# The next norm's mean square from sums of x^2, x·u and u^2 in a two-block fp32r kernel on one core

## The chip, the core and the metric

The kernel runs on one core of a Trainium2 chip. The metric is the device time of one execution in microseconds. The engines are named as the profile names them: PE (matmuls), PEld (PE's weight loads), DVE (VectorE), ACT (ScalarE), POOL (GpSimd) and SP, which only issues transfers here. Each runs its own list of instructions in order; semaphores are the only order between them.

## The reference

Two layers (a mixer and an MLP, each between a norm ahead and a norm behind), and a second block with convolution and attention. 512 tokens, 1024 features, fp32. What the change touches is the residual stream and its norms:

```python
for l in range(DEPTH):                     # DEPTH = 2
    h = rms_norm(x, g_pre_mix[l]) * (1 + sc_mix) + sh_mix
    y = mixer(h, ...)                      # its last step: [h_m, a] @ w_out
    x = x + gt_mix * rms_norm(y, g_post_mix[l])
    h = rms_norm(x, g_pre_mlp[l]) * (1 + sc_mlp) + sh_mlp
    f = square(relu(h @ w_ff1[l])) @ w_ff2[l]
    x = x + gt_mlp * rms_norm(f, g_post_mlp[l])
# second block, first line
h = rms_norm(x, pre_g) * (1 + sc) + sh
...
def rms_norm(x, g): return x * rsqrt(mean(x * x) + 1e-6) * g
```

## The kernel before

**Layout.** Everything is [128 features x 512 tokens], so that a full activation is 8 tiles (`x[n]`, `y[n]`, `h_hi[n]`, `h_lo[n]`). The sum over features is taken by a matmul with a matrix of ones, which also leaves it in all 128 partitions of one PSUM bank (there are 8).

**GEMMs.** Each product is three fp32r matmuls (`three`, L571 to L573): w_lo with h_hi, w_hi with h_lo, w_hi with h_hi. A weight block is 512 rows x 512 columns in two pieces of 128 x 1024. SP issues a piece's DMA into `w_raw` (4 pieces), ACT rounds it to `w_hi` (L1043), POOL subtracts to `w_lo` (L2122); there are two blocks of split weights (`HL` = 2). `weight_plan` fixes the order of all blocks, and between many of them a piece for the small products of the modulation ("gemv", L541). On each engine `feed.need` and `feed.prefetch` set at which point of its program it does its part of the next block. A group of a GEMM has four output tiles; for K = 1024 it takes two blocks, k 0 to 3 for all four tiles, then k 4 to 7, tile after tile, 12 matmuls each. So the first 48 matmuls of a GEMM need h 0 to 3 and then on one by one, and the second block needs h 4 to 7 and the second block's weights.

**The junction.** Four times the output y of one GEMM (w_out of a mixer, or down3, the last quarter of the MLP, whose tiles are added to y by DVE, L1857) becomes the input h of the next: mix0 to mlp0, mlp0 to mix1, mix1 to mlp1, mlp1 to second. In the program:

- while y's tiles come out, ACT squares each (`square_of`, L1112) and POOL adds the square to `ssum` (`add_square`, L2154); after the eighth, PE sums over partitions (`finish_square`, L655);
- ACT loads the table for Ln and Exp (L1106) and makes rstd (L1084, L1087);
- DVE makes the new x in 16 passes (`residual`: L1656, y·g·rstd in place, and L1650, the old x added). In the mixer the old x is read back from DRAM into `x_old` while w_out runs;
- ACT squares each new x (`mean_square`, L1101), POOL adds the even ones (L2144), PE sums (L646 and L644), ACT makes the second rstd;
- DVE and ACT make h (`modulate`): DVE x·s·rstd (L1641), ACT h_hi (L1117), DVE h_lo (L1631), one tile after the other.

```python
def residual(c, tiles, ready, g, old):
...
    for n in range(DT):
...
        dve.e.scalar_tensor_tensor(tiles[n][:, :], tiles[n][:, :], g[:, n:n + 1], rstd[:, :], ALU.mult, ...
        if n:
            add_old(n - 1)
    add_old(DT - 1)
```

## Time and profile before

| | us |
|---|---|
| median of 3 runs | 2661.18 (2659.67 to 2664.2) |
| the profiled execution | 2671.69 |
| its span, first to last instruction | 2670.1 |
| PE busy in it | 2423.8 |
| mean granted TensorE clock | 0.943 of full |
| the four stretches from a last matmul to h's first | 108.9 |

The span is that of one execution; all rows come from it. In the groups of rows a time has the form "start, duration" for the timeline; in brackets at a row's end stand the engine's idle time ahead of it and the instruction that ended that. "x2" is two instructions shown as one row.

### The profile page before, as it was taken

To read this page: it belongs to the slowest core of one execution; us is meant where nothing else is said; L and a number is where in the kernel's file an instruction comes from. 1 tells how busy PE (TensorE), PEld (TensorE's weight loads), DVE (VectorE), ACT (ScalarE), POOL (GpSimd) and SP (SyncE) were. 2 spreads that over 40 slices of the span, in tenths; PEclk is the share of its full clock that TensorE was granted. 3 is DMA by queue.
4 is the path that set the end of the run, shared out by engine and by line. 5 is a ranking of instruction groups with operands and counts; after the bars stand their busy time and mean duration, and the time that the engine had idled before them with its cause. 6 is when DMAs were issued, how large, how long until landed. Compare 5 with 4: busy or idle time off the path is not lost.

```text
span 2670.1 us, 28692 instructions
## 1 busy us (share of the span) xinstructions
PE 2423.8 (91%) x11181; PEld 1855.1 (69%) x11181; DVE 1001.9 (38%) x1872; ACT 1008.6 (38%) x1651; POOL 1116.2 (42%) x616
## 2 busy tenths in 40 slices
PE   5999879899999989987989999987997888999997
PEld 2777647577777758764756777775786666888886
DVE  1678852131112169985213111215211582203322
ACT  2335564333223232556434331324222573322223
POOL 1347724433434534872443343452432322444443
PEclk7999989899999989998989999998998998999998
DMA  6544301244453333220123343332222111343331
GB/s 208 197 158 150 103 1 48 95 158 158 165 178 131 95 96 91 87 69 7 48 95 107 130 135 134 102 88 87 64 63 62 48 25 33 102 129 100 89 101 48
DMA packets 166678, 265.72 MB, mean 100 GB/s; under 512 B 28304, under 2 KB 52368, under 8 KB 166544
## 3 DMA queue, kind: packets, MB, share of 16 engines
q1 hardware_dynamic: 158192, 249.54, 29.5%
q10 hardware_dynamic: 8352, 14.35, 1.6%
q8 instruction: 89, 1.46, 0.2%
q14 instruction: 45, 0.37, 0.0%
HBM read 255.46 MB, written 8.39 MB: 99 GB/s over the span
## 4 chain that ended last, share of the span: by engine, by line
PE 77%; DVE 10%; ACT 6%; POOL 3%; issue 2%; DMA 1%; SPq 0%; DVEq 0%; ACTq 0%
PE bank L571 23%; PE bank L573 22%; PE bank L572 22%; DVE bank L1751 3%; DVE acc L1777 2%; PE bank L541 2%; DVE y L1656 1%; POOL w_lo L2122 1%; PE bank L860 1%; PE bank L699 1%; POOL conv_acc L2168 1%; PE bank L846 1%; DVE x_all L1650 1%; PE bank L553 1%; PE bank L836 1%
## 5 line engine op out<-in xcount | busy, mean ns | idle before, releaser
L2122 POOL TENSOR_TENSOR w_lo<-w_raw,w_hi 128x1024 fp32r<-128x1024 f32 x344 | 815.1, 2392 | 1057.5 <-ACT w_hi L1043 1057.0
L571 PE MATMUL bank<-h_hi,w_lo 128*128 128x512 f32 x1728 | 699.1, 405 | 67.0 <-POOL w_lo L2122 39.1
L572 PE MATMUL bank<-h_lo,w_hi 128*128 128x512 f32 x1728 | 681.1, 394 | 0.0
L573 PE MATMUL bank<-h_hi,w_hi 128*128 128x512 f32 x1728 | 681.0, 394 | 0.0
L1043 ACT ACTIVATE w_hi<-w_raw 128x1024 fp32r<-128x1024 f32 x344 | 341.6, 1040 | 840.0 <-PE bank L573 813.0
L571 PEld LDWEIGHTS bank<-h_hi,w_lo 128*128 128x128 f32 x1728 | 328.7, 190 | 191.4 <-issue 115.3
L573 PEld LDWEIGHTS bank<-h_hi,w_hi 128*128 128x128 f32 x1728 | 329.2, 191 | 71.4
L572 PEld LDWEIGHTS bank<-h_lo,w_hi 128*128 128x128 f32 x1728 | 329.9, 191 | 66.3 <-issue 3.1
L1751 DVE SCALAR_TENSOR_TENSOR bank<-a_pad,params,bank 128x512 f32<-128x512 f32 x406 | 275.8, 748 | 1.9
L571 PE MATMUL bank<-f_hi,w_lo 128*128 128x512 f32 x512 | 202.2, 395 | 7.7 <-DVE columns L1596 7.7
L573 PE MATMUL bank<-f_hi,w_hi 128*128 128x512 f32 x512 | 200.2, 391 | 0.0
L572 PE MATMUL bank<-f_lo,w_hi 128*128 128x512 f32 x512 | 199.9, 391 | 0.0
L1846 DVE SCALAR_TENSOR_TENSOR bank<-bank,tmp 128x512 f32<-128x512 f32 x64 | 44.7, 699 | 311.1 <-ACT tmp L1344 311.1
L571 PEld LDWEIGHTS bank<-f_hi,w_lo 128*128 128x128 f32 x512 | 96.4, 188 | 38.4 <-issue 10.1
L1857 DVE TENSOR_TENSOR y<-y,bank 128x512 f32<-128x512 f32 x48 | 33.0, 687 | 239.0 <-PE bank L573 239.0
L573 PEld LDWEIGHTS bank<-f_hi,w_hi 128*128 128x128 f32 x512 | 96.5, 188 | 20.6
L572 PEld LDWEIGHTS bank<-f_lo,w_hi 128*128 128x128 f32 x512 | 96.4, 188 | 19.4
L2168 POOL TENSOR_TENSOR conv_acc<-conv_acc,tap_product 128x512 f32<-128x512 f32 x60 | 78.0, 1299 | 68.9 <-ACT tap_product L1215 68.9
L1656 DVE SCALAR_TENSOR_TENSOR y<-y,columns,tmp 128x512 f32<-128x512 f32 x32 | 31.6, 996 | 181.8 <-ACT tmp L1087 181.8
L2278 POOL TENSOR_TENSOR bias<-toeplitz,mask 128x256 f32<-128x256 f32 x48 | 34.9, 746 | 126.7 <-DMA toeplitz<-in_rpb_padded 70.2
L1777 DVE SCALAR_TENSOR_TENSOR acc<-x_m_f,params,acc 128x511 f32<-128x511 f32 (+2 forms) x48 | 75.8, 1579 | 25.7 <-ACT acc L1245 24.6
L541 PE MATMUL bank<-w_raw,columns 128*32 128x512 f32 x480 | 69.4, 654 | 7.9 <-DMA w_raw<-in_w_ada 7.0
(287 smaller groups left out, 3235.0 us busy)
## 6 DMA issues: line engine op xcount, KB each, us to landing
w_raw<-in_w_ff SPq DMA_DIRECT2D x128, 512.0 KB, 4.3
w_raw<-in_w_in SPq DMA_DIRECT2D x112, 512.0 KB, 3.7
w_raw<-in_w_ada SPq DMA_DIRECT2D x96, 512.0 KB, 4.7
w_raw<-in_w_in SPq DMA_DIRECT2D x64, 256.0 KB, 3.1
w_raw<-in_w_out SPq DMA_DIRECT2D x32, 512.0 KB, 3.8
w_raw<-in_w_mod SPq DMA_DIRECT2D x24, 512.0 KB, 5.6
x_spill<-x_all ACTq DMA_DIRECT2D x3, 2048.0 KB, 10.6
x_old<-x_spill ACTq DMA_DIRECT2D x2, 2048.0 KB, 9.2
```

Of the source, the lines that this page charges most:

```text
L541: m = pe.e.matmul(ps[32 * j:32 * j + 32, :], cact[:, c0 + 4 * kh + j:c0 + 4 * kh + j + 32], raw[s][:, 512 * k:512 * k + 512], start=kh == ...
L571: pe.e.matmul(ps, w_lo[t][:, c0:c0 + P], hi, start=first, stop=False, skip_group_check=True)
L572: pe.e.matmul(ps, w_hi[t][:, c0:c0 + P], lo, start=False, stop=False, skip_group_check=True)
L573: return pe.e.matmul(ps, w_hi[t][:, c0:c0 + P], hi, start=False, stop=last, skip_group_check=True)
L1043: act.e.activation(w_hi[t][:, place], raw[s][:, 0:size], ACT.Copy).then_inc(w_hi_ready.mark(p), 1)
L1656: dve.e.scalar_tensor_tensor(tiles[n][:, :], tiles[n][:, :], g[:, n:n + 1], rstd[:, :], ALU.mult, ALU.mult).then_inc(res_prod.mark(c, n), 1)
L1751: m = dve.e.scalar_tensor_tensor(conv_acc[i][:, :] if last else acc, src, w, acc, ALU.mult, ALU.add)
L1777: dve.e.scalar_tensor_tensor(acc[:, back:], xf[:, 0:T - back], w, acc[:, back:], ALU.mult, ALU.add).then_inc(conv4.mark(l, n, k), 1)
L1846: dve.e.scalar_tensor_tensor(ps, ps, 0.0, t1, ALU.max, ALU.mult).then_inc(up_sq.mark(l, q, n), 1)
L2122: pool.e.tensor_tensor(w_lo[t][:, place], raw[s][:, 0:size], w_hi[t][:, place].bitcast(F32), ALU.subtract).then_inc(raw_free[s], 1)
L2168: pool.e.tensor_tensor(conv_acc[i][:, :], conv_acc[i][:, :], tap_prod[:, :], ALU.add).then_inc(pool_tap.mark(l, i, k), 1)
L2278: pool.e.tensor_tensor(bias[t][:, v, :].rearrange("p (k b) -> p k b", k=ROWS), src, mask[:, v, :].rearrange("p (k b) -> p k b", k=ROWS), A ...
```

## The change

The mean square of the new x is not taken from the new x any more. With u = y·g (g the gate's and the post norm's gain, a column) and r1 the rstd of y, the new x is x + r1·u, so

sum(new x^2) = sum(x^2) + 2·r1·sum(x·u) + r1^2·sum(u^2).

sum(x^2) is `x_sum`, carried from junction to junction and kept over the mixer in DRAM beside x (`sum_spill`). The other two are gathered while y's tiles come out.

- ACT: `square_of` also squares y·g (L1159 of the new kernel). Eight squares per junction more, and the eight squares of the new x less.
- DVE: per tile of y one product y·g·x (`add_xu`, L1744), its add (L1748), the add of u's square (`add_uu`, L1734). At mix to mlp four of the products come ahead of w_out's second group, when `x_old` is back.
- POOL: no adds of squares of the new x; of y's squares seven are added and not eight. The eighth goes to PE.
- PE (`norm_sums`): y^2 in two matmuls, x·u and u^2 in one each. Two of their banks are kept, for r1 and r2, until h is made and only given up after the next GEMM's first group (`sums_free`).
- After the sums: ACT Ln and Exp to r1 (and a copy of it to SBUF), its part of the next block of weights, then Ln and Exp to r2; DVE five passes from the sums to `x_sum`. Then DVE makes x and h in one loop (`next_norm`): x 0, x 1, then for each n the product for h n, x n+2, h_lo n.
- The columns of gains (`gate_columns`, `scale_columns`) are made ahead of the last group rather than at the junction. Behind mix0's first norm ACT copies `x_sum` (L1144).

```diff
+AFTER = {"mix0": "mlp0", "mlp0": "mix1", "mix1": "mlp1", "mlp1": "second"}
...
+            def norm_sums(c):
+
+                yy = banks.fix(("yy", c), 6, (res_prod, (c, DT - 1)))
+                pe.wait_ge(*sq_added.at(c, "post", DT - 2))
+                pe.e.matmul(yy[:, :], ones[:, :], ssum[:, :], start=True, stop=False)
+                pe.wait_ge(*squared.at(c, "post", DT - 1))
+                pe.e.matmul(yy[:, :], ones[:, :], sq_ring[(DT - 1) % 2][:, :], start=False, stop=True).then_inc(
+                    full.mark("yy", c), 1)
+                uu = banks.fix(("uu", c), 7, (h_tmp, (AFTER[c], DT - 1)))
+                xu = banks.take(("xu", c), (x_new, (c, DT - 1)))
+                pe.wait_ge(*xu_step.at(c, DT - 1, "add"))
+                pe.e.matmul(xu[:, :], ones[:, :], xu_sum[:, :], start=True, stop=True).then_inc(
+                    banks.close(("xu", c)), 1)
+                pe.wait_ge(*uu_added.at(c, DT - 1))
+                pe.e.matmul(uu[:, :], ones[:, :], uu_sum[:, :], start=True, stop=True).then_inc(full.mark("uu", c), 1)
+                feed.prefetch()
+
+            def sums_free(c):
+                for key in ("yy", "uu"):
+                    banks.release((key, BEFORE[c]))
...
+                if gain is not None:
+                    act.wait_ge(*col_step.at(c, 2))
+                    if n > 2:
+                        act.wait_ge(*uu_added.at(c, n - 2))
+                    dst = uu_ring[n % 2] if n else uu_sum
+                    act.e.activation(dst[:, :], tile, ACT.Square, scale=gain[:, n:n + 1]).then_inc(
+                        uu_squared.mark(c, n), 1)
+
+            def finish_norm(c):
+                act.e.preload_act_table_set(LN_EXP)
+                for bank, key, src in (("yy", (c, "post"), banks.of["yy", c]), ("uu", (AFTER[c],), x_sum)):
+                    dst = banks.of[bank, c]
+                    if bank == "yy":
+                        act.wait_ge(*full.at("yy", c))
+                    else:
+                        act.wait_ge(*sum_step.at(c, "sum"))
+                    act.e.activation(dst[:, :], src[:, :], ACT.Ln, bias=eps_col, scale=1.0 / D).then_inc(
+                        rstd_ln.mark(*key), 1)
+                    act.wait_ge(*rstd_ln.at(*key))
+                    if bank == "yy":
+                        act.e.activation(sq_ring[0][:, :], dst[:, :], ACT.Exp, scale=-0.5).then_inc(
+                            rstd_copy.mark(c), 1)
+                    act.e.activation(dst[:, :], dst[:, :], ACT.Exp, scale=-0.5).then_inc(rstd_ready.mark(*key), 1)
+                    if bank == "yy":
+                        feed.prefetch()
...
+            def add_uu(c, n):
+                if n == 0:
+                    return
+                dve.wait_ge(*uu_squared.at(c, n))
+                if n > 1:
+                    dve.wait_ge(*uu_added.at(c, n - 1))
+                dve.e.tensor_tensor(uu_sum[:, :], uu_sum[:, :], uu_ring[n % 2][:, :], ALU.add).then_inc(
+                    uu_added.mark(c, n), 1)
+
+            def add_xu(c, n, ready, gain, old):
+
+                dve.wait_ge(*ready)
+                dve.wait_ge(*col_step.at(c, 2))
+                if n > 1:
+                    dve.wait_ge(*xu_step.at(c, n - 1, "add"))
+                dst = xu_tmp if n else xu_sum
+                dve.e.scalar_tensor_tensor(dst[:, :], y[n][:, :], gain[:, n:n + 1], old, ALU.mult, ALU.mult).then_inc(
+                    xu_step.mark(c, n), 1)
+                if n:
+                    dve.wait_ge(*xu_step.at(c, n))
+                    dve.e.tensor_tensor(xu_sum[:, :], xu_sum[:, :], xu_tmp[:, :], ALU.add).then_inc(
+                        xu_step.mark(c, n, "add"), 1)
+
+            def next_norm(c, gain, old, sum_old, s, sh):
+
+                to = AFTER[c]
+                r1, xu, r2 = banks.of["yy", c], banks.of["xu", c], banks.of["uu", c]
+                v = sum_tmp[:, :]
+                dve.wait_ge(*rstd_copy.at(c))
+                dve.wait_ge(*full.at("uu", c))
+                dve.e.tensor_tensor(v, r2[:, :], sq_ring[0][:, :], ALU.mult).then_inc(sum_step.mark(c, 0), 1)
+                dve.wait_ge(*sum_step.at(c, 0))
+                dve.e.scalar_tensor_tensor(v, xu[:, :], 2.0, v, ALU.mult, ALU.add).then_inc(sum_step.mark(c, 1), 1)
+                dve.wait_ge(*sum_step.at(c, 1))
+                dve.wait_ge(*rstd_ready.at(c, "post"))
+                dve.e.tensor_tensor(v, v, r1[:, :], ALU.mult).then_inc(sum_step.mark(c, 2), 1)
+                dve.wait_ge(*sum_step.at(c, 2))
+                dve.e.tensor_tensor(v, v, sum_old, ALU.add).then_inc(sum_step.mark(c, 3), 1)
+                dve.wait_ge(*sum_step.at(c, 3))
+                dve.e.tensor_scalar(x_sum[:, :], v, 0.0, None, ALU.max).then_inc(sum_step.mark(c, "sum"), 1)
+
+                def new_x(n):
+                    if n:
+                        dve.wait_ge(*x_new.at(c, n - 1))
+                    dve.e.scalar_tensor_tensor(xu[:, :], y[n][:, :], gain[:, n:n + 1], r1[:, :], ALU.mult,
+                                               ALU.mult).then_inc(res_prod.mark(c, n), 1)
+                    dve.wait_ge(*res_prod.at(c, n))
+                    dve.e.tensor_tensor(x[n], xu[:, :], old(n), ALU.add).then_inc(x_new.mark(c, n), 1)
+
+                new_x(0)
+                new_x(1)
+                dve.wait_ge(*rstd_ready.at(to))
+                for n in range(DT):
+                    if n >= 4:
+                        dve.wait_ge(*h_ready.at(to, n - 4))
+                    dve.wait_ge(*x_new.at(c, n))
+                    dve.e.scalar_tensor_tensor(mod_tmp[n % 4][:, :], x[n], s[:, n:n + 1], r2[:, :], ALU.mult,
+                                               ALU.mult).then_inc(h_tmp.mark(to, n), 1)
+                    if n + 2 < DT:
+                        new_x(n + 2)
+                    dve.wait_ge(*h_hi_ready.at(to, n))
+                    dve.e.scalar_tensor_tensor(h_lo[n][:, :], mod_tmp[n % 4][:, :], sh[:, n:n + 1],
+                                               h_hi[n][:, :].bitcast(F32), ALU.add, ALU.subtract).then_inc(
+                        h_ready.mark(to, n), 1)
...
+                def old_x(n):
+                    add_xu(c, n, y_copied.at(c, n), g_mixo[l], x_old[:, n, :])
+
+                def w_out(n):
+                    old_x(n)
+                    add_uu(c, n)
+
+                gemm(f"w_out{l}", 0, 2 * DT, lambda n: add_uu(c, n))
                 dve.wait_ge(*x_back.at(l))
-                residual(c, y, lambda n: y_copied.at(c, n), g_mixo[l], lambda n: x_old[:, n, :])
+                for n in range(4):
+                    old_x(n)
+                gemm(f"w_out{l}", 1, 2 * DT, w_out)
+                dve.wait_ge(*sum_back.at(l))
+                next_norm(c, g_mixo[l], lambda n: x_old[:, n, :], x_sum_old[:, :], s_mlp[l], mod[l][:, 24:32])
                 c = f"mlp{l}"
                 feed.prefetch()
-                modulate(c, s_mlp[l], mod[l][:, 24:32])
...
+                    if q == 3:
+                        add_xu(c, n, y_added.at(c, q, n), g_mlpo[l], x[n])
+                        add_uu(c, n)
...
-                    add_square(c, n)
+                    if n < DT - 1:
+                        add_square(c, n)
```

**Order on DVE, last tile of down3 in layer 0 and what follows.** y_71 to y_78 are the tiles of y, tmp_81 the rstd, columns the gains. Before:

```order
L1857 TENSOR_TENSOR y_77<-y_77,bank 128x512 [waits y_added,bank_full]
L1857 TENSOR_TENSOR y_78<-y_78,bank 128x512 [waits y_added,bank_full]
L1626 TENSOR_TENSOR columns<-columns,params_58 128x8 [waits mod_ready]
L1656 SCALAR_TENSOR_TENSOR y_71<-y_71,columns,tmp_81 128x512 [waits y_added,column_step,rstd_ready]
L1656 SCALAR_TENSOR_TENSOR y_72<-y_72,columns,tmp_81 128x512 [waits y_added]
L1650 TENSOR_TENSOR x_all<-x_all,y_71 128x512 [waits residual_product]
L1656 SCALAR_TENSOR_TENSOR y_73<-y_73,columns,tmp_81 128x512 [waits y_added]
```

After (tmp_85 is the running sum of x·u, tmp_84 that of u^2, tmp_82 and tmp_83 the squares of u by ACT, tmp_81 the value v, tmp_79 the copy of r1):

```order
L2000 TENSOR_TENSOR y_77<-y_77,bank 128x512 [waits bank_full]
L1744 SCALAR_TENSOR_TENSOR xu_tmp<-y_77,columns,x_all 128x512 [waits xu_step,y_added]
L1748 TENSOR_TENSOR tmp_85<-tmp_85,xu_tmp 128x512 [waits xu_step]
L1734 TENSOR_TENSOR tmp_84<-tmp_84,tmp_82 128x512 [waits uu_added,uu_squared]
L2000 TENSOR_TENSOR y_78<-y_78,bank 128x512 [waits bank_full]
L1744 SCALAR_TENSOR_TENSOR xu_tmp<-y_78,columns,x_all 128x512 [waits xu_step,y_added]
L1748 TENSOR_TENSOR tmp_85<-tmp_85,xu_tmp 128x512 [waits xu_step]
L1734 TENSOR_TENSOR tmp_84<-tmp_84,tmp_83 128x512 [waits uu_added,uu_squared]
L1758 TENSOR_TENSOR tmp_81<-bank,tmp_79 128x512 [waits bank_full,rstd_copy]
L1760 SCALAR_TENSOR_TENSOR tmp_81<-bank,tmp_81 128x512 [waits x_sum_step]
L1763 TENSOR_TENSOR tmp_81<-tmp_81,bank 128x512 [waits rstd_ready,x_sum_step]
L1765 TENSOR_TENSOR tmp_81<-tmp_81,x_sum 128x512 [waits x_sum_step]
```

Between the add of y_77 and that of y_78 stand three passes where there were none, and behind y_78's three more and then the five of the sum, ahead of any new x.

**Order on DVE, x and h at the same junction.** Before, the end of x and the start of h:

```order
L1656 SCALAR_TENSOR_TENSOR y_78<-y_78,columns,tmp_81 128x512 [waits y_added]
L1650 TENSOR_TENSOR x_all<-x_all,y_77 128x512 [waits residual_product]
L1650 TENSOR_TENSOR x_all<-x_all,y_78 128x512 [waits residual_product]
L1620 TENSOR_SCALAR columns<-columns 128x8
L1622 TENSOR_TENSOR columns<-columns,params_59 128x8 [waits column_step]
L1641 SCALAR_TENSOR_TENSOR tmp_82<-x_all,columns,tmp_81 128x512 [waits x_new,rstd_ready,column_step]
L1641 SCALAR_TENSOR_TENSOR tmp_83<-x_all,columns,tmp_81 128x512 [waits x_new]
L1631 SCALAR_TENSOR_TENSOR h_lo_95<-tmp_82,columns,h_hi_87 128x512 [waits h_hi_ready]
L1641 SCALAR_TENSOR_TENSOR tmp_84<-x_all,columns,tmp_81 128x512 [waits x_new]
L1631 SCALAR_TENSOR_TENSOR h_lo_96<-tmp_83,columns,h_hi_88 128x512 [waits h_hi_ready]
```

After, from the second x on:

```order
L1772 SCALAR_TENSOR_TENSOR bank<-y_72,columns,bank 128x512 [waits x_new]
L1775 TENSOR_TENSOR x_all<-bank,x_all 128x512 [waits residual_product]
L1784 SCALAR_TENSOR_TENSOR tmp_82<-x_all,columns,bank 128x512 [waits rstd_ready]
L1772 SCALAR_TENSOR_TENSOR bank<-y_73,columns,bank 128x512 [waits x_new]
L1775 TENSOR_TENSOR x_all<-bank,x_all 128x512 [waits residual_product]
L1789 SCALAR_TENSOR_TENSOR h_lo_98<-tmp_82,columns,h_hi_90 128x512 [waits h_hi_ready]
L1784 SCALAR_TENSOR_TENSOR tmp_83<-x_all,columns,bank 128x512
L1772 SCALAR_TENSOR_TENSOR bank<-y_74,columns,bank 128x512 [waits x_new]
L1775 TENSOR_TENSOR x_all<-bank,x_all 128x512 [waits residual_product]
L1789 SCALAR_TENSOR_TENSOR h_lo_99<-tmp_83,columns,h_hi_91 128x512 [waits h_hi_ready]
```

Each tile of h has a tile of x between its two passes, where there was a block of x ahead and a block of h behind.

**Order on ACT, same junction.** Before, from the last square of y on:

```order
L1112 ACTIVATE tmp_80<-y_78 128x512 [waits square_added,y_added]
L1106 ACT_TABLE_LOAD
L1084 ACTIVATE tmp_81<-bank,misc 128x512 [waits bank_full]
L1087 ACTIVATE tmp_81<-tmp_81 128x512 [waits rstd_ln]
L1090 ACT_TABLE_LOAD
L1101 ACTIVATE tmp_86<-x_all 128x512 [waits x_new]
...
L1101 ACTIVATE tmp_80<-x_all 128x512 [waits square_read,x_new]
L1043 ACTIVATE w_hi_54<-w_raw_51 128x1024 [waits w_landed2]
L1043 ACTIVATE w_hi_54<-w_raw_52 128x1024 [waits w_landed3]
L1084 ACTIVATE tmp_81<-bank,misc 128x512 [waits bank_full]
L1087 ACTIVATE tmp_81<-tmp_81 128x512 [waits rstd_ln]
```

After:

```order
L1153 ACTIVATE tmp_80<-y_78 128x512 [waits square_added,y_added]
L1159 ACTIVATE tmp_83<-y_78,columns 128x512 [waits uu_added]
L1163 ACT_TABLE_LOAD
L1170 ACTIVATE bank<-bank,misc 128x512 [waits bank_full]
L1174 ACTIVATE tmp_79<-bank 128x512 [waits rstd_ln]
L1176 ACTIVATE bank<-bank 128x512
L1083 ACTIVATE w_hi_54<-w_raw_51 128x1024 [waits w_landed2]
L1083 ACTIVATE w_hi_54<-w_raw_52 128x1024 [waits w_landed3]
L1170 ACTIVATE bank<-x_sum,misc 128x512 [waits x_sum_step]
L1176 ACTIVATE bank<-bank 128x512 [waits rstd_ln]
```

The rounding of the next block (w_hi_54) stood behind the eight squares of the new x, and stands between the two rstds now; POOL's half of it waits for it as before.

## Rows read from the trace of the kernel before

**Rows 1.** The page, busy us of each engine (share of the span).

```profile
PE 2423.8 (91%) x11181; PEld 1855.1 (69%) x11181; DVE 1001.9 (38%) x1872; ACT 1008.6 (38%) x1651; POOL 1116.2 (42%) x616
```

**Rows 2.** Table of windows, the four junctions: us; busy by engine; clock, DMA, GB/s.

```profile
509.04:536.32 27.28, 11.69 (x13) 3.21 (x13) 14.54 (x20) 12.82 (x18) 5.83 (x4) 0.61 0.00 0
928.40:955.96 27.56, 11.86 (x13) 3.13 (x13) 15.55 (x24) 14.11 (x19) 10.51 (x7) 0.62 0.12 36
...
sum 108.91, PE 46.32 PEld 12.56 DVE 61.52 ACT 53.87 POOL 33.33; mean PE 11.58 PEld 3.14 DVE 15.38 ACT 13.47 POOL 8.33
```

**Rows 3.** Waits of PE: out, line, releaser: us, count, longest.

```profile
PE bank L646 <- ACT tmp L1101: 34.4, 15, 5.6
```

**Rows 4.** Timeline of PE, layer 0's junction A, and one sum in layer 1.

```profile
511.81 2.05 PE L655 MATMUL bank<-tmp,ones 128*128 128x512 f32 x2 [2.78 <-POOL tmp L2154]
...
551.30 0.39 PE L571 MATMUL bank<-h_hi,w_lo 128*128 128x512 f32 x1
...
1797.18 1.10 PE L655 MATMUL bank<-tmp,ones 128*128 128x512 f32 x2 [2.87 <-POOL tmp L2154]
```

**Rows 5.** Timeline of DVE, same junction.

```profile
515.34 1.41 DVE L1656 SCALAR_TENSOR_TENSOR y<-y,columns,tmp 128x512 f32<-128x512 f32 x2 [85.84 <-ACT tmp L1087]
...
533.88 1.41 DVE L1641 SCALAR_TENSOR_TENSOR tmp<-x_all,columns,tmp 128x512 f32<-128x512 f32 x2 [6.32 <-ACT tmp L1087]
...
539.40 0.75 DVE L1631 SCALAR_TENSOR_TENSOR h_lo<-tmp,columns,h_hi 128x512 fp32r<-128x512 f32 x1
...
543.37 1.63 DVE L1631 SCALAR_TENSOR_TENSOR h_lo<-tmp,columns,h_hi 128x512 fp32r<-128x512 f32 x2
```

**Rows 6.** Timeline of ACT, same junction.

```profile
510.35 1.28 ACT L1106 ACT_TABLE_LOAD   x1
513.90 0.69 ACT L1084 ACTIVATE tmp<-bank,misc 128x512 f32<-128x512 f32 x1 [2.27 <-PE bank L655]
514.62 0.63 ACT L1087 ACTIVATE tmp<-tmp 128x512 f32<-128x512 f32 x1
...
544.12 1.99 ACT L1043 ACTIVATE w_hi<-w_raw 128x1024 fp32r<-128x1024 f32 x2
```

**Rows 7.** Timeline of POOL, layer 0, last group of w_out and junction A.

```profile
499.39 4.76 POOL L2122 TENSOR_TENSOR w_lo<-w_raw,w_hi 128x1024 fp32r<-128x1024 f32 x2 [6.12 <-ACT w_hi L1043]
...
507.69 1.29 POOL L2154 TENSOR_TENSOR tmp<-tmp,tmp 128x512 f32<-128x512 f32 x1 [0.84 <-ACT tmp L1112]
...
545.24 4.74 POOL L2122 TENSOR_TENSOR w_lo<-w_raw,w_hi 128x1024 fp32r<-128x1024 f32 x2 [16.28 <-ACT w_hi L1043]
```

**Rows 8.** Timeline of PE, junction B of layer 0: the mark.

```profile
969.86 0.39 PE L571 MATMUL bank<-h_hi,w_lo 128*128 128x512 f32 x1
```

**Rows 9.** Timeline of POOL, last group of down3 in layer 0 and junction B.

```profile
918.75 4.78 POOL L2122 TENSOR_TENSOR w_lo<-w_raw,w_hi 128x1024 fp32r<-128x1024 f32 x2 [4.66 <-ACT w_hi L1043]
...
948.57 4.64 POOL L2122 TENSOR_TENSOR w_lo<-w_raw,w_hi 128x1024 fp32r<-128x1024 f32 x2 [0.27 <-ACT w_hi L1043]
```

**Rows 10.** Passes that meet: POOL's timeline; DVE L1777, ns min/median/max, from 202; DVE's timeline.

```profile
201.10 5.65 POOL L2122 TENSOR_TENSOR w_lo<-w_raw,w_hi 128x1024 fp32r<-128x1024 f32 x2
...
L1777 DVE SCALAR_TENSOR_TENSOR acc<-x_m_f,params,acc x3: 1665/2227/2764, 202.3 to 207.3; 128x511 f32<-128x511 f32 x1, 128x510 f32<-128x510 f32 x1, 128x509 f32<-128x509 f32 x1
...
521.06 1.75 DVE L1656 SCALAR_TENSOR_TENSOR y<-y,columns,tmp 128x512 f32<-128x512 f32 x1
```

**Rows 11.** Groups by form, DVE: count, busy us, mean ns, idle ahead.

```profile
L1857 DVE TENSOR_TENSOR y<-y,bank 128x512 f32<-128x512 f32 x48 | 33.0, 687 | 239.0 <-PE bank L573 239.0
...
L1650 DVE TENSOR_TENSOR x_all<-x_old,y 128x512 f32<-128x512 f32 x16 | 10.7, 680 | 0.0
...
L1819 DVE TENSOR_SCALAR row_negm<-row_t 4x512 f32<-4x512 f32 x2 | 0.8, 414 | 0.1
```

**Rows 12.** Table of windows, up0's first block at either clock.

```profile
536.30:541.60 5.30, 5.28 (x12) 3.33 (x12) 5.30 (x9) 2.90 (x4) 0.00 (x0) 0.50 0.01 3
543.00:551.30 8.30, 8.30 (x40) 6.83 (x37) 1.87 (x3) 2.62 (x3) 4.74 (x2) 1.00 0.67 192
```

83 lines of the change are left out of this document (52 added, 31 removed).

## The prediction

> **What bounds the kernel now.** I read the busy times first, then the waits of PE, then the timeline engine by engine around the places where PE waits for a norm. PE is busy for 91% of the span [rows 1]. The change touches four junctions: twice w_out to up0 (I call it A), once down3 to layer 1's glu and once down3 to the second block's q2 (B). From the end of the last matmul of one GEMM to the first of the next, all four together take 108.9 us, 4.1% of the span [rows 2]. PE's own list of waits names the same place: 34.4 us for squares of the new x (L646) alone [rows 3]. So at a junction no engine is loaded; a chain runs through ACT, POOL, PE and DVE, and the time is its length.
>
> **Junction A today**, in layer 0: the last matmul ends at 509.04 and h's first product starts at 536.32 [rows 2]; the post norm's sum starts at 511.81, the second block of up0 at 551.30 [rows 4]. That last one is the mark that I use: what happens before it can be made up for by matmuls waiting less. Two things hold it. DVE does 16 passes for x and 16 for h, one after the other, and ends them with h_lo 7 at 545.00 [rows 5]. And the weights of the second block are rounded by ACT only after h_hi 7 (start 544.12) and split by POOL until 549.98 [rows 6, 7]: 5.8 us after h_hi 7, 1.3 us before PE wants them. **Junction B** has no such weights: both blocks are split in time, and PE's mark is 969.86, where the 48 matmuls of the first block are through, for a last down3 matmul ending at 928.40 [rows 2, 8].
>
> **What goes**, at each junction: eight squares of x on ACT, three adds on POOL, five matmuls on PE, a rstd. That is 529 to 532.5 and what led there, all of the 18.5 us between x's first pass (515.34) and h's first (533.88) [rows 5]. But the 12.2 us of DVE's passes for x stay: they only move between those for h. Most of the 18.5 us is thus not gone for the last tiles of h, only for the first.
>
> **What comes, and when.** Per tile of y DVE gets one product y\*g\*x (as L1631, 0.75 us [rows 5]), an add of it and an add of u's square (as L1650, 0.68 us each) [rows 11]. In B it also has y's own add, 0.69 us. Without any wait that is 2.1 us in A and 2.8 us in B, against a tile every 2.72 us (12 matmuls of 0.227 us). All three have two operands in SBUF, and POOL is at work beside them: it splits a block (4.76 us) and adds three squares of y (1.3 us each) in the last group [rows 7]. What this costs is in the trace. Where POOL and a two-operand pass of DVE meet, they take turns: DVE's pass ends 0.55 us after POOL's, POOL's next starts behind it. DVE's 0.75 us pass took 2.76 us beside a w_lo, which itself took 5.65 us for two; beside one of POOL's adds it took 1.75 us [rows 10].
>
> *A*, drawn with these: tiles 4 to 7 are copied at 501.5, 504.2, 507.0, 509.7. DVE's product 4 ends at 502.35 (after the first w_lo half), its add at 505.1 (second half), u's add at 506.75, product 5 at 508.45 and its add at 510.1 (each after one of POOL's adds); then POOL has nothing more and seven passes at 0.67 follow: 514.75. PE's sum of x\*u starts at 514.15, that of u^2 ends at 518.05: 2.05 us each at the lower clock, as the row at 511.81 [rows 4]. If the clock stays up (the same pair took 1.10 us at 1797.18 [rows 4]) it is 516.3. ACT's table load, Ln and two Exp (1.28, 0.69, 0.63, 0.63) [rows 6] run beside it and are done at 514.8. Then five passes of DVE: 0.70, 0.75, 0.70, 0.68 and 0.41 (a tensor_scalar, as L1819 [rows 11]) with 0.03 between them: 521.4. ACT's second Ln and Exp (1.4) lie beside new x 0 and 1 (2.9 us). From there DVE issues h_tmp n, product n+2, add n+2, h_lo n. Passes that wait for nothing follow each other 0.08 us before the one ahead ends (two took 1.41 us, one 0.75 [rows 5]): 0.66, 0.77 (the add waits for it), 0.60, 0.66, so 2.69 us a tile where it was 1.33. h_lo 0 ends at 527.1, h_lo 3 at 535.2 (was 540.2 [rows 5]), and with tiles 6 and 7 (2.2 us each, ACT's h_hi in the middle) h_hi 7 ends at 544.1, h_lo 7 at 545.0: exactly where they were. PE's first block: 39 matmuls from 535.2 and 1.3 us of gemv; at the lower clock 0.43 us a matmul, at the full one 0.227 [rows 12]. If the clock rises as late behind the first product as in those rows, it ends at 548. But the second block's weights are there only at 544.1 + 5.8 = 549.9. So PE gains 551.3 - 550.0 = **1.3 us**, at most 3.0 with warm sums.
>
> *B*: y's adds start at 920.27, 922.99, 925.71, 928.43 if PE is on time (0.03 us after each tile's last matmul ends, one tile every 2.72 us back from 928.40), and POOL splits a block at 918.75 [rows 9]. Product 4 ends at 921.7, its add at 924.5, u's add at 926.1, behind two w_lo halves and one of POOL's adds. From there each tile takes 0.70 + 0.77 + one collision + 0.68 + 0.68 = 3.8 us: y 5 at 926.75, y 6 at 930.5, y 7 at 934.25, the last add of u^2 at 936.3. That is 7.9 us after the last matmul; in order on DVE, y's add itself is what is queued behind the new passes. PE: y^2 at 934.95, x\*u 936.8, u^2 938.7 to 940.7, at the lower clock since PE had stood for over 4 us. ACT ends its Exps at 939.05, and only then rounds the next block (1.99 us), which POOL splits until 945.0 (it did so at 948.57, with DVE idle) [rows 9]. DVE's fourth step, v + sum of x^2, has two SBUF operands and comes at 942.95, into the second half: 945.5; the max 945.9. h_lo 3 then ends 13.8 us later (as in A, 521.4 to 535.2), 959.7; 39 matmuls take 11.3 us, so the block is through at 971.0, against 969.86. PE **loses 1.2 us** (0.5 to 2.5 by when the clock rises).
>
> *Nothing, and why:* ACT's extra square per tile (0.63) fits its 2.72; uu's bank and yy's are held past the first group, which needs four of the other six; x_sum's copy at mix0 stands beside h_tmp 0; the spill of x_sum is 0.26 MB behind x's own on ACT's queue, awaited by DVE a hundred us later; its return stands behind x_old's, which lands some 20 us ahead of tile 4. x_old's eight passes fall in a stretch where DVE is idle. ctx_tok and rope are issued after h_hi 7, some 5 us later in the second block, 20 us ahead of their use on PE. If these covers went, each would cost under 1 us.
>
> **A page against this.** r1 and r2 stay in PSUM, so 24 passes a junction read PSUM where they read SBUF. An add of 512 columns from PSUM took 687 ns (L1857), from SBUF 680 ns (L1650) [rows 11]: 0.2 us a junction. The Trainium skill, "VectorE: DVE Perf Modes", in its section on the TRN2 errata, gives 62 cycles of 0.96 GHz more for a PSUM source. By that estimate it is 1.5 us a junction. The trace disagrees, and the sum goes by the rows.
>
> **Sum.** 2 x (-1.3) + 2 x 1.2 = -0.2 us on the profiled execution's 2670.1 us span. That execution took 2671.7 us, 0.4% over the median of the runs, 2661.2. Taken off the median: **2661 us**. A measurement of this kernel can tell some 0.2% (5.3 us) from no change.
>
> **Rivals.**
> 1. *DVE and POOL don't hinder each other as drawn*, or the passes slip in between. Then sums end 2.8 us after the last matmul. In A h starts 4.5 us earlier and the mark is 545.7, a gain of 5.6; in B h_lo 3 ends at 950.2, the mark is 961.5, a gain of 8.3. Together 27.8: 2633 us. Against it stand the 1.75 and 2.76 us passes [rows 10]; for it, that they are of scalar_tensor_tensor, not of the plain adds. Chance 0.11. Half of it, where plain adds are spared or POOL's work shifts away: 2648 us, 0.16.
> 2. *The backlog reaches PE* (slower). In down3's first group POOL splits the block after next only behind its add for tile 3, which waits for y 3, which stands behind DVE's passes for tiles 0 to 2. With the durations above I draw the split as done at 917.4, and PE wants it at 917.5 (one block, 10.9 us, ahead of 928.40). From 3.8 us a tile upward PE waits one for one. At 4.5 us a tile it stands 2 us, and the last group ends 2 us later too: 4 us per B more, 2 x (-1.3) + 2 x 5.2 = +7.8, 2669 us. For it: DVE's load of 2.8 us a tile alone exceeds 2.72. Chance 0.18.
> 3. *PSUM operands cost what the page says*: 4 x 1.5 = 6.2 us, 2667 us. Against it: 7 ns in the rows. 0.05.
> 4. *The clock holds through the sums*: A gains 1.7 more each, B 0.3 (POOL's split holds it): 2657 us, within the bound. It shares the forecast's chance of 0.50.
>
> **Numbers.** Faster: 0.16 + 0.11 + 0.03 of the forecast's own spread = 0.30. Slower: 0.18 + 0.05 + 0.01 = 0.24. Same 0.46. The range 2645 to 2671 leaves out rival 1 in full and the tails.
>
> **What would show it.** Right: at A h_lo 3 some 5 us earlier and h_hi 7 where it was, PE then waiting for w_lo; at B y 7's add 5 to 6 us after its matmul, DVE's 0.7 us passes stretched to 1.2 to 2.8 us where POOL works, and PE's mark a little later than 41.5 us after the last matmul. Wrong: passes of 0.68 us throughout (rival 1), or PE waiting for w_lo inside down3 (rival 2). If h's period in the interleaved loop is not 2.7 us, A's term goes with 8 times the difference.

## The result

| | kernel before | changed kernel |
|---|---|---|
| median, first comparison | 2660.2 us (7 runs) | 2673.8 us (7 runs) |
| ratio, 95% interval | | 1.0047 (1.0035 to 1.0059) |
| median, second comparison (experiment 5) | 2662.7 us (23 runs) | 2671.6 us (8 runs) |
| ratio, 95% interval | | 1.0032 (1.0022 to 1.0042) |
| profiled executions, span | 2670.1, 2654.6 us | 2672.6, 2670.2 us |

The change makes the kernel slower: by 9 to 13 us by the ratios, 8.9 and 13.5 us by the medians. That is clear of zero in both comparisons, and small (0.3 to 0.5%). Forecast were 2661 us and no change. The time lies outside the range of 2645 to 2671 us. One execution of a_pe (experiment 9) took 4067 us at a granted clock of 0.55 and stands in none of its figures.

The first profile of each kernel hides it: that of the kernel before was 11 us over the median of its runs, so against it the changed kernel is only 2.5 us longer. I profiled the kernel before a second time (span 2654.6 us) and compare with both.

The busy times of the changed kernel, on its page, answer to [rows 1]:

```profile
PE 2415.5 (90%) x11165; PEld 1855.5 (69%) x11165; DVE 1113.2 (42%) x1980; ACT 1005.4 (38%) x1652; POOL 1101.9 (41%) x600
```

DVE has 108 passes and 111 us more. PE has 16 matmul records fewer. The waits of PE, in the same columns as [rows 3]; first the kernel before, then the changed one:

```profile
PE bank L571 <- DVE h_lo L1631: 21.8, 5, 6.2
```

```profile
PE bank L588 <- DVE h_lo L1789: 54.3, 16, 12.0
PE bank L588 <- POOL w_lo L2271: 42.1, 10, 19.0
```

The 34.4 us for squares of x are gone. What PE waits for now is h itself: 54.3 us where it was 21.8.

**Junction A, layer 0.** The timeline of PE in the changed kernel (start, duration), from the last matmul of w_out to the mark and behind it:

```profile
506.94 0.39 PE L590 MATMUL bank<-hm_hi,w_hi 128*128 128x512 f32 x1
508.12 1.10 PE L679 MATMUL bank<-tmp,ones 128*128 128x512 f32 x2 [0.80 <-POOL tmp L2303]
...
512.65 1.10 PE L686 MATMUL bank<-tmp,ones 128*128 128x512 f32 x2 [2.58 <-DVE tmp L1748]
...
524.35 0.77 PE L588 MATMUL bank<-h_hi,w_lo 128*128 128x512 f32 x1 [9.21 <-DVE h_lo L1789]
...
526.96 0.80 PE L588 MATMUL bank<-h_hi,w_lo 128*128 128x512 f32 x1 [1.00 <-DVE h_lo L1789]
...
547.18 0.47 PE L588 MATMUL bank<-h_hi,w_lo 128*128 128x512 f32 x1 [1.97 <-issue]
...
548.27 0.63 PE L589 MATMUL bank<-h_lo,w_hi 128*128 128x512 f32 x1
```

Counted from the start of the last matmul of w_out, the first product of h comes 10.3 us earlier than before (17.4 us behind it, was 27.7), the mark at 547.18 only 2.4 us earlier. PE stood for 1.97 us ahead of it, and POOL's timeline says for what; its split ends at 547.08:

```profile
542.38 4.70 POOL L2271 TENSOR_TENSOR w_lo<-w_raw,w_hi 128x1024 fp32r<-128x1024 f32 x2 [34.41 <-ACT w_hi L1083]
```

Behind the mark a matmul's row is 0.63 us long again instead of 0.39, as at the lower clock. Tables of windows of the changed kernel and of the second profile of the kernel before, the same stretches counted from the last matmul (us; busy of PE, PEld, DVE, ACT, POOL with counts; granted clock; DMA share; GB/s):

```profile
533.00:548.00 15.00, 13.03 (x51) 8.61 (x50) 7.57 (x12) 4.79 (x6) 4.70 (x2) 0.84 0.33 106
548.00:553.00 5.00, 5.00 (x19) 2.93 (x18) 0.00 (x0) 2.26 (x3) 2.96 (x2) 0.66 0.38 105
```

```profile
530.00:545.00 15.00, 13.79 (x55) 9.67 (x56) 9.64 (x15) 7.18 (x10) 4.75 (x2) 0.89 0.31 97
545.00:550.00 5.00, 5.00 (x26) 3.21 (x26) 0.00 (x0) 2.48 (x3) 2.67 (x2) 1.00 0.41 134
```

In the 5 us behind the mark PE issued 19 matmuls where it had issued 26, at a granted clock of 0.66 where it had 1.00. Over the whole second block, from the mark to the 96th matmul with h, the changed kernel takes 13.6 us where both profiles of the kernel before take 11.9 (12.4 where they take 10.7 in layer 1). So 1.7 us of the 2.4 are given back there.

**Junction B, layer 0.** DVE's timeline in the changed kernel, from the add of y's tile 4 on; the second add shown is that of tile 7:

```profile
918.32 0.69 DVE L2000 TENSOR_TENSOR y<-y,bank 128x512 f32<-128x512 f32 x1 [5.41 <-PE bank L590]
919.04 2.64 DVE L1744 SCALAR_TENSOR_TENSOR xu_tmp<-y,columns,x_all 128x512 f32<-128x512 f32 x1
921.72 1.67 DVE L1748 TENSOR_TENSOR tmp<-tmp,xu_tmp 128x512 f32<-128x512 f32 x1
923.31 0.68 DVE L1734 TENSOR_TENSOR tmp<-tmp,tmp 128x512 f32<-128x512 f32 x1
...
931.44 0.67 DVE L2000 TENSOR_TENSOR y<-y,bank 128x512 f32<-128x512 f32 x1
...
933.55 0.68 DVE L1734 TENSOR_TENSOR tmp<-tmp,tmp 128x512 f32<-128x512 f32 x1
...
940.10 2.87 DVE L1765 TENSOR_TENSOR tmp<-tmp,x_sum 128x512 f32<-128x512 f32 x1
```

and POOL's beside it:

```profile
916.36 4.77 POOL L2271 TENSOR_TENSOR w_lo<-w_raw,w_hi 128x1024 fp32r<-128x1024 f32 x2 [1.20 <-ACT w_hi L1083]
...
937.76 4.66 POOL L2271 TENSOR_TENSOR w_lo<-w_raw,w_hi 128x1024 fp32r<-128x1024 f32 x2 [7.40 <-ACT w_hi L1083]
```

The last matmul ended at 926.44. y 7's add ends 5.7 us later, the last add of u^2 7.8 us later (drawn: 5.8 and 7.9). From tile 5 on a tile takes 3.8 us, as drawn. The passes are stretched where POOL works, as drawn: 2.64 and 1.67 us, and 2.87 us for the fourth step of the sum.

**The whole program by stretches.** Start times of PE's matmuls, in us. A junction runs here from the last matmul of the old GEMM to the 96th with h, so that what is given back just behind the mark is in it; "mlp" is what lies between A and B of a layer, "mix1" between B and the next A, "rest" from the last junction to the last matmul. The stretch ahead of A of layer 0 is not in the table: it takes 508.7 and 503.7 us before, 506.9 and 504.5 us in the changed kernel.

| | A, layer 0 | mlp0 | B, layer 0 | mix1 | A, layer 1 | mlp1 | B, layer 1 | rest |
|---|---|---|---|---|---|---|---|---|
| before, 1st profile | 54.5 | 364.8 | 52.5 | 398.5 | 53.3 | 361.6 | 56.7 | 815.4 |
| before, 2nd | 53.4 | 364.8 | 51.2 | 394.7 | 53.5 | 361.5 | 56.8 | 811.3 |
| changed, 1st | 53.9 | 365.3 | 52.6 | 398.7 | 52.6 | 363.6 | 60.1 | 814.9 |
| changed, 2nd | 53.9 | 365.3 | 52.6 | 398.7 | 52.6 | 363.6 | 60.0 | 815.2 |

The mark itself (49th matmul with h, counted from the start of the last one of the old GEMM) stands at 42.65 us at both A in the first profile of the kernel before (41.5 and 42.8 in the second) and at 40.25 in the changed one; at B at 41.9 and 40.4 before (40.6 and 40.4 in the second profile), 42.0 and 43.8 after.

### The profile page after: what moved, and what is told of

It reads as the page before. It is cut to its first block, busy times and chain, and to the rows that moved or that the text cites. A ratio compares the mean times of both kernels' runs of the same rounds, so it can differ in the third digit from the quotient of the medians.

```text
span 2672.6 us, 28747 instructions
## 1 busy us (share of the span) xinstructions
PE 2415.5 (90%) x11165; PEld 1855.5 (69%) x11165; DVE 1113.2 (42%) x1980; ACT 1005.4 (38%) x1652; POOL 1101.9 (41%) x600
## 4 chain that ended last, share of the span: by engine, by line
PE 75%; DVE 12%; ACT 6%; issue 4%; POOL 2%; DMA 1%; SPq 0%; DVEq 0%; ACTq 0%
PE bank L588 22%; PE bank L590 21%; PE bank L589 21%; DVE bank L1883 3%; DVE acc L1909 2%; PE bank L558 2%; POOL w_lo L2271 2%; PE bank L737 1%; PE bank L900 1%; PE bank L886 1%; PE bank L718 1%; POOL conv_acc L2315 1%; DVE xu_tmp L1744 1%; PE bank L570 1%; DMA w_raw<-in_w_ada 1%
## 5 line engine op out<-in xcount | busy, mean ns | idle before, releaser
L588 PE MATMUL bank<-h_hi,w_lo 128*128 128x512 f32 x1728 | 704.2, 408 | 110.2 <-DVE h_lo L1789 54.3
L1411 ACT ACTIVATE tmp<-bank 128x512 f32<-128x512 f32 x64 | 38.2, 598 | 80.4 <-PE bank L590 80.4
```

Source lines behind the costliest of these rows:

```text
L588: pe.e.matmul(ps, w_lo[t][:, c0:c0 + P], hi, start=first, stop=False, skip_group_check=True)
L1411: act.e.activation(t1, banks.of["up", l, q, n][:, :], ACT.Relu).then_inc(up_relu.mark(l, q, n), 1)
```

## The experiments

Eleven runs, nine of them of edited kernels, in three groups (experiments 1 to 3, of four runs; 4 to 7, of four; 8 and 9, of three); those of a group ran on one chip, beside the kernel before. My first theory was that the loss is made at B, by DVE's backlog, and that A is near zero. Rivals: A loses too, by the clock; or the loss is outside the junctions.

**1. The kernel before, profiled anew.** No edit.

> The kernel before, profiled anew, since its first profiled execution (2671.7 us) was 11 us over the median of its runs. If the +13.5 us of the medians are made at the junctions, this profile has a span near 2659 us, and against it the changed kernel is later by some us at the junctions' marks (the 49th matmul behind the last GEMM, 42.7 us at A and 41.9 and 40.4 us at B in the first profile; the changed kernel has 40.2, 42.0 and 43.8). If the first profile was only late for a reason away from the junctions (waits in the mixer, the start), the marks stay and the difference shows elsewhere.

Measured: span 2654.6 us. The marks at A stay within 1.2 us (41.5 and 42.8), B's first is 1.3 us earlier (40.6). Most of the 15 us between the two profiles of one kernel lies outside the junctions: 4.9 us ahead of A of layer 0, 3.8 us in mix1 and 4.1 us behind B of layer 1. Neither half of the expectation holds alone: against this profile the changed kernel's first is 18 us longer, and 4.3 us of that are made in the four junctions.

The slow profile was therefore a poor base for small terms, and one of its rows that I leaned on, the mark 969.86 [rows 8], was late by 1.3 us. The two matmuls of the post norm's sum ran there at the lower clock (1.12 and 1.06 us), in the second profile they took 0.67 and 0.59 us.

Much of what differs between the two profiles is the granted clock. The same 15 us of layer 1's attention, counted from the same matmul, in the first profile and in the second (columns as in [rows 2]):

```profile
1230.00:1245.00 15.00, 9.97 (x30) 6.68 (x31) 8.58 (x24) 12.46 (x22) 5.03 (x4) 0.78 0.00 0
```

```profile
1222.80:1237.80 15.00, 10.84 (x42) 7.14 (x41) 8.24 (x21) 13.05 (x24) 5.04 (x4) 0.89 0.00 0
```

**2. Only A, or only B, in the new form.**

```diff
+FAST = ('mix0', 'mix1')
...
-                norm_sums(c)
+                (norm_sums if c in FAST else finish_square)(c)
                 c = f"mlp{l}"
+                if BEFORE[c] not in FAST:
+                    mean_square(c)
```

This is a_only; b_only has `('mlp0', 'mlp1')`. And so on each engine; the other junctions run the old functions.

> Only the two junctions w_out to up0 in the new form; down3's two are as before (sum of x^2 for layer 1's A copied by ACT behind mix1's norm, as at mix0). My theory (B's backlog on DVE makes the loss, A is near zero): within 0.2% of before, -4 to +2 us. Rival (A loses as well, since the slow pace of h and the wait for the second block's weights let the clock down): +4 to +8 us. Rival (the loss is outside the junctions: sum spill, copy, columns): half or more of the +13.5 us here.

> Only the two junctions behind down3 in the new form; w_out's two as before, no spill of the sum. My theory: the whole loss, +9 to +15 us. Rival (A loses as well): +5 to +9 us. Rival (outside the junctions): the same as for the other half, some +6 us each.

Measured, against 2662.3 us for the kernel before: a_only 2663.4, ratio 1.0002 (0.9987 to 1.0018); b_only 2666.6, ratio 1.0018 (1.0005 to 1.0030). B loses, by 4 to 5 us, and A alone neither gains nor loses within its interval. My theory wanted 9 to 15 us of B, the first rival 5 to 9; neither came. The two halves add up to some 5 us where the whole is 9 to 13, and the intervals (about 4 us each way for A alone, 3 for B alone) are too wide to say whether anything is missing. Experiments 3, 4 and 8 look at the parts.

**3. The second block's weights early, at A.** ACT and POOL step one block further while the sums are taken.

```diff
+            def ahead(self):
+                while len(self.ready) < HL:
+                    self.step()
...
                     if bank == "yy":
                         feed.prefetch()
+                        if c[:3] == "mix":
+                            feed.ahead()
```

> The changed kernel, and at the two A junctions ACT and POOL round and split the second block of up0 while DVE makes the sums, not behind h_hi 7. Theory as predicted (at A the second block's weights hold the mark, and behind the 2 us wait the clock drops): PE finds them ready, the wait goes and matmuls behind the mark take 0.39 us throughout: 2 to 4 us per junction, 4 to 8 us faster than the changed kernel, +6 to +9 us against before. Rival (POOL's split, now beside DVE's passes, costs the sums what it saves): no change against the changed kernel.

Measured: 2665.3 us against 2662.3, ratio 1.0010 (1.0001 to 1.0019): 3 us over the kernel before, where 6 to 9 were expected, so by the ratios it won back 6 to 10 us of the changed kernel's loss and not 4 to 8. The split runs at 512.79, beside PE's sums:

```profile
512.79 4.66 POOL L2277 TENSOR_TENSOR w_lo<-w_raw,w_hi 128x1024 fp32r<-128x1024 f32 x2 [6.04 <-ACT w_hi L1087]
```

The wait ahead of the mark is gone, the mark is at 38.35 and 38.7 us, and the matmuls at the lower clock in that stretch of A go from 23 to 13 or 14. The stretches of A take 50.2 and 49.3 us where the changed kernel's take 53.9 and 52.6: 3.6 and 3.3 us each, of which 1.9 and 1.6 are the mark and the rest is the clock behind it. So the prediction's limit for A (the weights) is shown, and so is the second cost of that wait. All profiles agree on the second: in the eight A junctions where PE waits 1.95 to 2.7 us ahead of the mark, 6 to 14 matmuls at the lower clock follow it (the changed kernel, a_only, b_short_adds); in the eighteen others PE doesn't wait there and none follow. h's slow pace alone does not do it, since h comes in turns here too.

**4. The price of the backlog at B.** x·u and u^2 of tiles 1 to 6 are summed over 16 of 512 columns in down3, so the next norms' sums lack the rest of these tiles.

```diff
+                w = 16 if c[:3] == "mlp" and 0 < n < DT - 1 else T
-                dve.e.scalar_tensor_tensor(dst[:, :], y[n][:, :], gain[:, n:n + 1], old, ALU.mult, ALU.mult)...
+                dve.e.scalar_tensor_tensor(dst[:, 0:w], y[n][:, 0:w], gain[:, n:n + 1], old[:, 0:w], ALU.mult, ...
```

> The changed kernel with DVE's products x*u and both adds in down3 cut to 16 of 512 columns for tiles 1 to 6; the sums of these tiles are left out of the next norm. It prices the backlog. As predicted (y 7's add comes 5.8 us late because DVE's passes are queued ahead of it): the add comes within 0.1 us of its matmul, the sums end some 5 us after the last matmul and not 10 to 11, and the B marks are 4.5 to 6 us earlier; 9 to 12 us faster than the changed kernel. Rival (the slow h loop and the low clock set the mark, the backlog is hidden behind ACT's and PE's sums): marks under 2 us earlier.

The adds of both sums are cut to `0:w` in the same way. Measured: 2657.9 us, ratio to the kernel before 0.9985 (0.9974 to 0.9996), 13.7 us faster than the changed kernel on the same chip (2671.6; expected 9 to 12). y 7's add, in DVE's timeline, and the sums, in PE's (the last matmul ended at 920.83):

```profile
921.31 0.68 DVE L2003 TENSOR_TENSOR y<-y,bank 128x512 f32<-128x512 f32 x1
```

```profile
921.50 1.10 PE L679 MATMUL bank<-tmp,ones 128*128 128x512 f32 x2 [0.67 <-POOL tmp L2306]
...
924.58 1.02 PE L689 MATMUL bank<-tmp,ones 128*128 128x512 f32 x2
```

The add stands 0.5 us behind its matmul and the sums end 4.8 us behind it (11.4 us in the changed kernel). The marks are at 37.9 us at both B, 4.1 and 5.9 us earlier. mlp0 is back at 364.8 us and mlp1 at 361.5. So DVE's passes in down3 cost 4.1 and 5.9 us at B's marks, and without them the marks would be 2.5 to 4.0 us earlier than in the kernel before (40.4 to 41.9). The edit takes away the passes' own time and their collisions with POOL together; it doesn't tell them apart. Of the 13.7 us some 3 are not of B: mlp1 and mix1 take 2.1 and 1.5 us less, of which 0.4 us is backlog (see below) and the rest is not shown to be.

**5. The changed kernel again.** No edit.

> The changed kernel again, profiled a second time and timed beside the variants. Theory: +0.3 to +0.6% against before (the first time 0.47%); the B marks again 1 to 3.5 us later than before's 40.4 to 41.9, mix0's first GEMM again 1 to 1.5 us late behind the copy of the sum. Rival (the first comparison was mostly the clock's luck at short waits of PE): within 0.2%.

Measured: 2671.6 us, ratio 1.0032 (1.0022 to 1.0042). Its stretches repeat the first profile's within 0.2 us everywhere but ahead of A of layer 0 (2.5 us less), so the table above is no luck of one execution.

**6. x first, then h**, in the changed kernel.

```diff
-                new_x(0)
-                new_x(1)
+                for n in range(DT):
+                    new_x(n)
...
-                    if n + 2 < DT:
-                        new_x(n + 2)
```

> The changed kernel with all eight x made ahead of h, as in the kernel before, in place of in turns. Prices the interleaving. By the prediction's drawing h_hi 7 ends at the same time either way, PE starts 8 us later on h 0 but runs without gaps, and the marks at A stay (weights), at B they come 1 to 3 us later. Rival (the gaps between h tiles keep the clock low, so dense h is as good): marks within 1 us, and no second drop of the clock behind A's mark.

Measured: 2674.8 us (4 runs), ratio 1.0046 (1.0033 to 1.0060) to before, 3 us more than the changed kernel by the medians, with intervals that overlap. At A the marks are at 40.5 us, unchanged within 0.3, and the stretches take 52.4 and 51.2 us, 1.4 us less than in turns: there are 11 matmuls at the lower clock and not 23. PE reaches the mark 0.9 us after the weights and doesn't wait there. At B they take 2.9 and 2.3 us more. Both halves of the expectation came in. Taking turns is worth 2 to 3 us where h bounds the mark, and costs 1.4 us where something else does.

**7. Only A, with the early weights.** Edits 2 (a_only) and 3 together.

> Only the two A junctions in the new form, with the second block's weights split during the sums; down3's junctions as before. Theory (A gains 4 us per junction once the weights are early, B is where the change loses): 6 to 8 us faster than before, ratio 0.997. Rival (the slow pace of h costs the clock elsewhere, so a gain at the mark is lost behind it): within 0.1% of before.

Measured: 2657.0 us against 2662.7, ratio 0.9984 (0.9975 to 0.9993). A's stretches take 50.3 and 49.4 us, 4 us less than before at each, but 4.2 us arrived by the ratio (5.7 by the medians) where 6 to 8 were expected. The profile has 0.6 to 0.9 us lost in mix0's first 96 matmuls and 1.6 us in mlp1.

The kernel before with the early weights alone was not run. Its traces say that it would have won little at the marks: there the split ends 0.4 to 1.4 us ahead of them, and PE doesn't wait for it.

**8. The spill of the sum issued later.**

```diff
-                act.wait_ge(*(sum_step.at("mlp0", "sum") if l else sum_kept.at(c)))
-                act.e.dma_start(sum_spill, x_sum[:, :]).then_inc(sum_spilled.mark(l), 16)
                 act.e.dma_start(wg[:, :, :], ...
...
                 for pair in range(4):
                     gemm(f"glu{l}{pair}", 0, DT, ...
+                    if pair == 1 and c in FAST:
+                        act.wait_ge(*(sum_step.at("mlp0", "sum") if BEFORE[c] in FAST else sum_kept.at(c)))
+                        act.e.dma_start(sum_spill, x_sum[:, :]).then_inc(sum_spilled.mark(l), 16)
```

> As a_early, with one edit: ACT issues the spill of x_sum behind the second glu GEMM and not ahead of the rounding of the next weights. Theory (in mix0 the third DMA issue on ACT's list holds the next block's rounding back: w_gates' issue took 1.72 us where it took 0.60, and PE's first glu GEMM came 1.0 us later in every kernel that spills): the 1.0 us goes, that GEMM stands as in the kernel before, and the whole is 1 us (mix0) to 2 us (mix1 too) faster than a_early. Rival (ACT's copy of the sum ahead of h is the cause): the 1.0 us stays.

Measured: 2655.2 us against 2661.8, ratio 0.9974 (0.9964 to 0.9984), the fastest median of all. That is 6.6 us under the kernel before where a_early, on another chip, was 5.7 under it: 0.9 us by the medians, 2.7 by the ratios. The stretch that it was made for is back at the time of the kernel before, 26.2 us where a_early has 27.1. ACT's timeline at mix0 (ACTq rows are transfers that it issues), in the kernel before (second profile), in the changed one, and in this one:

```profile
72.59 0.38 ACTq L1199 DMA_DIRECT2D x_spill<-x_all  x1
73.01 0.60 ACTq L1200 DMA_DIRECT2D w_gates_sb<-in_w_gates  x1
73.66 2.01 ACT L1043 ACTIVATE w_hi<-w_raw 128x1024 fp32r<-128x1024 f32 x2 [0.35 <-issue]
```

```profile
74.64 0.46 ACTq L1263 DMA_DIRECT2D x_spill<-x_all  x1
75.14 0.59 ACTq L1265 DMA_DIRECT2D sum_spill<-x_sum  x1
75.75 1.72 ACTq L1266 DMA_DIRECT2D w_gates_sb<-in_w_gates  x1
77.52 2.01 ACT L1083 ACTIVATE w_hi<-w_raw 128x1024 fp32r<-128x1024 f32 x2 [2.16 <-issue]
```

```profile
72.60 0.39 ACTq L1281 DMA_DIRECT2D x_spill<-x_all  x1
73.02 0.60 ACTq L1282 DMA_DIRECT2D w_gates_sb<-in_w_gates  x1
73.66 2.01 ACT L1095 ACTIVATE w_hi<-w_raw 128x1024 fp32r<-128x1024 f32 x2 [0.35 <-issue]
```

From the first matmul of layer 0 to the 96th, PE takes 26.2 to 26.5 us in the kernels that issue no spill here before the weights (before, b_only, a_late and experiment 9's) and 27.0 to 28.0 in those that do. The third issue costs its own 0.59 us and lengthens the next one (from 0.60 us to 1.72, and to 0.79 in the second profile; to 0.85, 0.92 and 0.98 in the five others that spill here). The rounding of the next block is queued behind it. ACT's copy of the sum, which a_late still has, shows no cost between these two points, so the rival is out.

**9. x·u summed by PE for tiles 4 to 7.** DVE writes the product as fp32r; PE sums it over features with rounded ones, for three of the four between the GEMM's own matmuls.

```diff
+                return pe.e.matmul(banks.of["xu", c][:, :], ones_r[:, :], xu_r[:, :], start=n == 4,
+                                   stop=n == DT - 1, skip_group_check=True)...
...
-                if n:
+                if 0 < n < 4:
                     dve.wait_ge(*xu_step.at(c, n))
                     dve.e.tensor_tensor(xu_sum[:, :], xu_sum[:, :], xu_tmp[:, :], ALU.add)...
```

> As a_late, and for y's tiles 4 to 7 the product x*u is written as fp32r and summed over features by PE (one 0.23 us matmul each, for three of them between w_out's own) in place of DVE's adds. Theory (DVE's last passes, each held by POOL, set the end of the sums at A, 5.8 us behind the last matmul): u^2's add ends 2.5 to 4 us earlier and so the mark; PE pays 0.7 us. 2 to 3 us per junction, 4 to 6 us faster than a_late. Rival (PE's own four fp32 sums of 1 us each become the chain): under 1 us per junction.

> All four junctions in the new form, with the early weights at A, the late spill, and tiles 4 to 7 of x*u summed by PE. Theory (B loses by the backlog of 3.8 us a tile; with 2.8 us a tile and less contention y 7's add comes within 1.5 us of its matmul): B's marks 3.5 to 5 us earlier than the changed kernel's 41.9 and 43.8, that is 1 to 3 us better than before's at each; all in all 2 to 6 us faster than a_pe. Rival (POOL's split and adds still hold DVE's passes, so that the backlog only halves): B at before's time, no gain over a_pe.

Measured, against 2661.8 us: a_pe (only A in the new form) 2658.7, ratio 0.9984 (0.9972 to 0.9997); all_pe (all four) 2655.6, ratio 0.9980 (0.9971 to 0.9989). Neither is better than a_late. a_pe was to be 4 to 6 us faster than a_late and is 3.5 slower; all_pe is 3.1 us faster than a_pe, inside the 2 to 6 expected. In a_pe A's stretches take 0.7 and 1.4 us less than a_late's, not 2 to 3. The last add of u^2 ends 3.1 us earlier, as expected, and PE's sums 4.3 us earlier, but DVE's steps now fall into POOL's early split and `x_sum` is ready only 0.9 us earlier. Why the whole is slower than a_late all the same is open: mix1 and the second block take 2.2 and 3.6 us more in its profile, where the kernel before's two profiles differ by 3.8 and 4.1. DVE's timeline in a_pe, and POOL's:

```profile
509.96 2.17 DVE L1813 TENSOR_TENSOR tmp<-tmp,x_sum_old 128x512 f32<-128x512 f32 x1
512.17 2.45 DVE L1815 TENSOR_SCALAR x_sum<-tmp 128x512 f32<-128x512 f32 x1
```

```profile
509.23 5.09 POOL L2335 TENSOR_TENSOR w_lo<-w_raw,w_hi 128x1024 fp32r<-128x1024 f32 x2 [6.50 <-ACT w_hi L1117]
```

4.6 us for two steps that took 0.86 and 0.43 us in a_late, and 0.69 and 0.43 in the changed kernel. all_pe has B's stretches at 49.4 and 55.0 us, 1.4 and 1.6 us better than a_late's, which has B in the old form; its marks are at 38.8 and 38.7 us, 1.6 us and more ahead of the kernel before's, as expected. But mlp0 takes 2.1 us more than a_late's and mlp1 also 2.1 more: in down3's last group PE, now itself in the chain, waits 0.79 us for a product (L696) that stands in DVE's backlog of the first group, and one matmul per tile is its own. In both layers this starts at the same matmuls. The loss ahead of B (4.2 us) is more than the gain at B (3.0).

## Why the prediction was wrong

At the junctions the mechanism was right. What failed is the sum, in three steps: it closed A's account at the mark, it took B's base from one row that was late, and it put everything outside the junctions at nothing. Terms from the table (mean of the two profiles each), beside the prediction's.

| | predicted | measured |
|---|---|---|
| A, layer 0 / layer 1 | -1.3 / -1.3 us | -0.1 / -0.8 us |
| B, layer 0 / layer 1 | +1.2 / +1.2 us | +0.7 / +3.3 us |
| mlp0, mlp1 | 0 | +0.4 / +2.1 us |
| mix0, first 96 matmuls | 0 | +1.2 us |
| sum | -0.2 us | +6.8 us |

The mean spans of the two profiles of each kernel differ by 9.0 us. The 2.2 us that the terms leave are mix1 (+2.1), the rest (+1.7) and the stretch ahead of A of layer 0 without its first term (-1.7). The two profiles of the kernel before differ by 3.8, 4.1 and 4.9 us in these three, so nothing can be read from them.

**A: the drawing held, the end of it was put too early.** The last add of u^2 ended 5.8 us behind the last matmul (drawn 5.7), h went in turns at 2.71 us a tile (drawn 2.69), h_lo 3 ended at 25.0 us (drawn 26.2; most of the sums ran at the full clock), and the weights held the mark. It is 2.4 us earlier than in the profile that the forecast used, inside the 1.3 to 3.0. What failed is the step that what happens ahead of the mark is all that counts. Behind PE's wait of 1.97 us at the mark the granted clock fell once more, and that cost 1.7 us at each A. Early weights (experiment 3) and x first (experiment 6) both end the wait, and the slow matmuls go from 23 to 13 or 14 and to 11. The line of h_lo 3:

```profile
531.59 0.74 DVE L1789 SCALAR_TENSOR_TENSOR h_lo<-tmp,columns,h_hi 128x512 fp32r<-128x512 f32 x1
```

**B: one row was taken for both, and it was the late one.** The drawing from y 4 to the sums was right to 0.9 us (12.3 us behind the last matmul, measured 11.4). The term was then made from layer 0's mark of 41.9 us and multiplied by two. In the six profiles with B in the old form ten of B's twelve marks are 40.2 to 40.7 us, and two are 41.9. Against 40.4 the same drawing (43.0) gives +2.6 us; the mark came at 42.0 in layer 0. At layer 1 the changed kernel's is 43.8: POOL's split there ran into the maximum (L1767) as well, and `x_sum` came 0.9 us later than at layer 0. The rest of the 1.8 us between the two is not explained, and in b_only, where the maximum was held at both B, the marks are 42.7 and 41.7. The price of the backlog, 9.5 us per B between the prediction's own two drawings (marks at 971.0 with collisions, 961.5 without), was 4.1 and 5.9 us by experiment 4.

**The rival "the backlog reaches PE"** (2669 us) came nearest to the time, by luck. Its wait is there, but small: the split ends at 915.16, and PE's block starts 0.34 us late. It makes mlp0's 0.4 us, and 0.4 of mlp1's 2.1, where 4 us per B were drawn.

```profile
915.30 0.47 PE L588 MATMUL bank<-f_hi,w_lo 128*128 128x512 f32 x1 [0.18 <-POOL w_lo L2271]
```

**Nothing, and why: one of these was something.** "The spill of x_sum is 0.26 MB behind x's own on ACT's queue" looked at the transfer and not at the instruction. It is ACT's third issue ahead of a rounding that PE waits for, and costs some 0.9 us at mix0 (experiment 8: 27.1 us to 26.2), 1.2 us in the mean of the changed kernel's profiles. That it does the same at mix1 is likely, but the stretch varies by 4 us for other reasons and does not show it.

**mlp1, +2.1 us: seen, only half explained.** 0.4 us is the same as mlp0's. The rest is the clock behind four waits of PE of 2.5 to 2.6 us between up and down GEMMs that both kernels have. In the kernel before the clock falls behind the first and second, in the changed kernel behind the second, third and fourth; one fall costs 1.5 to 1.6 us. Windows of the second profile of the kernel before and of the second profile of the changed one, each around the fourth:

```profile
1690.00:1702.00 12.00, 9.48 (x43) 7.53 (x42) 2.94 (x6) 4.35 (x6) 4.76 (x2) 1.00 0.23 69
```

```profile
1697.00:1709.00 12.00, 9.47 (x35) 7.37 (x34) 2.85 (x5) 4.22 (x6) 4.71 (x2) 0.86 0.25 68
```

The same wait passed without a fall of the clock in the one and with one in the other, and PE issued 43 matmuls or 35. Which waits it follows is the same in both profiles of either kernel, so it is no noise of an execution. It also goes with the change: mlp1 takes 361.5 to 361.9 us in the three profiles with A in the old form, and 363.1 to 365.3 in nine of the ten with A in the new one. The tenth is b_short_adds, with 361.5 and the falls of the kernel before. What decides which waits are followed by a fall was not tried, so the cause of 1.6 us of the +6.8 stays open. The forecast had put it at nothing.

**The page on PSUM.** The changed kernel's steps with one PSUM source, L1758 and L1760, took 0.69 us each, and L1765 with x_sum_old, both operands in SBUF, 692 ns, so the price that the Trainium skill, "VectorE: DVE Perf Modes", gives for a PSUM source in its section on the TRN2 errata is not seen here either. That rival was rightly small.

## What to carry to other kernels

Moving work from a serial chain into the tiles ahead of it pays only while the engine that gets it stays under the pace of the tiles, collisions with its neighbour counted: at 3.8 us a tile against 2.72 y's last add ended 5.7 us behind its matmul, and B's marks came at 42.0 and 43.8 us instead of 40.4. Where the new chain runs into another limit (the weights, here), free that with it: the same change lost 9 to 13 us as made and gained 6.6 us with the weights early, only where DVE had room, and its transfer issued late. A wait of PE costs itself and, where the granted clock falls behind it, more: 1.5 to 1.7 us each here. Cost an issued transfer by what stands behind it on the issuing engine's list, and take a reference mark from every place it occurs at, not from one.

## What the runs showed that I had not expected

- A wait of PE of 2.5 us is followed by a fall of the granted clock in one kernel (8 fewer matmuls in 12 us) and not in another at the same place, and in mlp1 the pattern repeats in both profiles of a kernel. Elsewhere the falls differ between two profiles of one kernel: the kernel before's are 15 us of span apart, 13 of them in the stretch ahead of A of layer 0, in mix1 and behind the last junction.
- Both profiles of the changed kernel have the same stretches from A of layer 0 on within 0.2 us, falls of the clock included.
- With a third transfer issued between two on ACT, the issue behind it took 0.79 to 1.72 us in seven profiles, where it took 0.60 us in the six without.
- POOL's split held a DVE pass with a single SBUF operand and a constant too: L1767 took 2.59 us at B of layer 1 where it took 0.43 at the other three junctions.
